# Setup turns of the memory rows and states beside the second to sixth weight block, memory norm and scaled rows in later blocks

**Trace summary.** How to read it: one execution, slowest core, us unless ns; L and a number is a source line. 1 busy time by engine, 2 the same in 40 slices (tenths; PEclk the granted TensorE clock), 3 DMA queues, 4 the chain that set the end, 5 groups by cost and what they waited for, 6 DMA issues and landing times.

```text
span 1484.9 us, 28518 instructions
## 1 busy us (share of the span) xinstructions
PE 1406.3 (95%) x11130; PEld 1338.0 (90%) x11130; DVE 922.6 (62%) x1773; ACT 596.9 (40%) x1033; POOL 197.3 (13%) x244
## 2 busy tenths in 40 slices
PE   6999898899999999999999898889999999999997
PEld 5799896799999999999987777777899999999997
DVE  5589957656653665366876666666766536643662
ACT  4645566534321222123556454554443312221322
POOL 3144304140000000000300422220200000000001
PEclk9899999999999999999999999999999999999999
DMA  8121323133322223322322433333323222232222
GB/s 236 43 58 58 100 82 97 54 110 105 97 87 86 86 85 89 96 83 64 102 84 73 134 117 93 94 96 87 110 80 96 86 86 86 89 93 88 83 69 71
DMA packets 223217, 134.90 MB, mean 91 GB/s; under 512 B 7739, under 2 KB 216336, under 8 KB 223063
## 3 DMA queue, kind: packets, MB, share of 16 engines
q1 hardware_dynamic: 214687, 111.32, 26.0%
q0 software_dynamic: 7840, 21.89, 4.8%
q10 hardware_dynamic: 584, 0.23, 0.1%
HBM read 126.19 MB, written 7.85 MB: 90 GB/s over the span
## 4 chain that ended last, share of the span: by engine, by line
PE 75%; DVE 14%; ACT 6%; issue 3%; ACTq 1%; DMA 0%; DVEq 0%
PE acc L541 62%; PE acc L725 3%; PE psX L675 2%; ACT w_hi L1168 2%; DVE softmax_stats L2110 1%; PE psT L675 1%; DVE conv_out L1741 1%; PE psX L553 1%; DVE w_lo L1643 1%; ACT exps L1505 1%; DVE root_row L1666 1%; DVE xa_lo L1678 1%; DVE psX L2108 1%; PE acc L553 1%; DVE turned L1654 1%
## 5 line engine op out<-in xcount | busy, mean ns | idle before, releaser
L541 PE MATMUL acc<-xa_hi,w_hi 128*128 128x272 f32 x1760 | 370.1, 292 | 5.4 <-DVE w_lo L1643 5.4
L541 PE MATMUL acc<-xa_hi,w_lo 128*128 128x272 f32 x1760 | 365.2, 289 | 0.0
L541 PE MATMUL acc<-xa_lo,w_hi 128*128 128x272 f32 x1760 | 364.2, 288 | 0.0
L1168 ACT ACTIVATE w_hi<-w_raw 128x1024 fp32r<-128x1024 f32 (+1 forms) x202 | 206.7, 1023 | 336.8 <-PE acc L541 304.1
L1643 DVE TENSOR_TENSOR w_lo<-w_raw,w_hi 128x1024 fp32r<-128x1024 f32 (+1 forms) x202 | 242.0, 1198 | 84.7 <-ACT w_hi L1168 83.0
L541 PEld LDWEIGHTS acc<-xa_hi,w_hi 128*128 128x128 f32 x1760 | 277.6, 189 | 11.3 <-DVE w_lo L1643 5.9
L541 PEld LDWEIGHTS acc<-xa_lo,w_hi 128*128 128x128 f32 x1760 | 277.9, 189 | 0.0
L541 PEld LDWEIGHTS acc<-xa_hi,w_lo 128*128 128x128 f32 x1760 | 276.1, 190 | 0.0
L541 PE MATMUL acc<-xb_hi,w_hi 128*128 128x272 f32 x896 | 194.5, 298 | 2.0 <-DVE xb_lo L2056 2.0
L541 PE MATMUL acc<-xb_hi,w_lo 128*128 128x272 f32 x896 | 185.6, 289 | 0.0
L541 PE MATMUL acc<-xb_lo,w_hi 128*128 128x272 f32 x896 | 185.0, 288 | 0.0
(11 more groups left out here) (340 smaller groups left out, 1990.1 us busy)
## 6 DMA issues: line engine op xcount, KB each, us to landing
w_raw<-in_w_up SPq DMA_DIRECT2D x88, 512.0 KB, 3.7
w_raw<-in_w_down SPq DMA_DIRECT2D x32, 512.0 KB, 3.8
w_raw<-in_w_in_a SPq DMA_DIRECT2D x14, 512.0 KB, 4.5
w_raw<-in_w_down SPq DMA_DIRECT2D x16, 384.0 KB, 3.4
w_raw<-in_w_kv SPq DMA_DIRECT2D x12, 512.0 KB, 3.8
k_pages<-in_cache_k POOLq DMA_DIRECT2D x96, 64.0 KB, 2.2
v_pages<-in_cache_v SPq DMA_DIRECT2D x96, 64.0 KB, 2.1
w_raw<-in_w_mem_kv SPq DMA_DIRECT2D x8, 512.0 KB, 3.8
```

The lines of the kernel that those rows point to most:

```text
L541: last = nc.tensor.matmul(acc[slot][:, c, 0:n], w, x[:, k, c * n:(c + 1) * n], start=(k == 0 and q == 0), stop=(k == kb - 1 and q == 2))
L1168: nc.scalar.activation(whi[:, slot % 2, 0:n], wraw[:, slot, 0:n], ACT.Copy).then_inc(w_hi_ready, 1)
```

**Starting point.**

- time, median of 3 runs: 1485.71 us (1484.7 to 1486.16)
- the profiled execution's own time: 1486.6 us
- its span: 1484.9 us
- TensorE (PE) busy: 1406.3 us, 95%
- VectorE (DVE) busy: 922.6 us, 62%
- ScalarE (ACT) busy: 596.9 us, 40%
- GpSimd (POOL) busy: 197.3 us, 13%
- mean granted TensorE clock: 0.986 of full

**Task.**

```python
# first layer, type A
h = rms(x, norm_mix[l])
a, g, mq = split(h @ w_in_a[l], [C_A, 2 * C_A])          # 768, 768, 256 columns
c = causal_dwconv(a * sigmoid(g), conv_a_prev[l], conv_a_w[l], conv_a_b[l])   # width 31
c = silu(layernorm(c, ln_a_g[l], ln_a_b[l]))
x = x + concat([c, mem_attend(rms(mq), mem_k[l], mem_v[l])]) @ w_out_a[l]
# both layers
k, v = split(rms(mem_prompt, norm_mem[l]) @ w_mem_kv[l], 2)      # mem_prompt: 256 x 1024
k = rms(k)                                                       # by head
gate, val = split(rms(x, norm_ffn[l]) @ w_up[l], 2)
x = x + (gelu(causal_dwconv(gate, ffn_prev[l], width 3)) * val) @ w_down[l]
```

**Modification.** The turns are no longer one block of work behind block 1. TensorE turns the FFN state beside chunks 4 and 6 of block 1, the memory rows beside every second chunk of block 2, the convolution state beside chunks 2 to 7 of block 3, and sums the squares of the memory beside chunks 0 to 3 of blocks 4 and 5. ScalarE empties the banks and takes the squares in the matching iterations; the root of the memory norm is taken in iteration 5. The 16 high halves (ScalarE) and 16 low halves (VectorE) of the scaled memory rows come in pairs at the ends of iterations 6 to 13. The turned memory rows move to another place in memory, where they last until then. VectorE's tap count in iteration 2 is 8 where it was 5.

```diff
--- before.py
+++ after.py
@@ -159,7 +159,8 @@
         cs, e = place("fold_scaled", [P, NSA], at=e)
         assert e <= endW
 
-        kTs, _ = place("k_pages_t", [P, DB * PAST], at=cursor[0])
+        k0 = cursor[0]
+        kTs, _ = place("k_pages_t", [P, DB * PAST], at=k0)
         memk, _ = place("mem_k", [P, 2, MC, MEM])
         memv, _ = place("mem_v", [P, 2, MB, MW])
         regC = cursor[0]
@@ -177,7 +178,7 @@
         crow, e2 = place("conv_state_rows", [4 * (TAPS - 1), 2, CA], at=w0 + 12 * T)
         assert e2 <= endW
         e1 = max(e1, eC)
-        memT, _ = place("mem_t", [P, KD, MEM], at=e1)
+        memT, _ = place("mem_t", [P, KD, MEM], at=k0)
         cu_hi, e2 = place("glu_hi", [P, CEXT], F32R, at=e1)
         cu_lo, e2 = place("glu_lo", [P, CEXT], F32R, at=e2)
         mT, e3 = place("mem_mix", [P, MC, T], at=e1)
@@ -612,31 +613,46 @@
 
             mm_step(0, 0, xa_hi, xa_lo, ready=xa_ready(0))
             model_square_sum("n0")
-            mm_step(1, 1, xa_hi, xa_lo)
-            pe.wait_ge(ld_mem, 16)
-            for j in range(4):
-                b = setup_bank(10 + j)
+            def turn_ffn_state(g):
+                if g == 0:
+                    pe.wait_ge(ld_state, 32)
+                b = setup_bank(10 + g)
+                for j in range(11):
+                    c = g * 11 + j
+                    last = nc.tensor.transpose(b[:, j * 32:(j + 1) * 32], frow[:, c * P:(c + 1) * P], ident[0:32, 0:32])
+                last.then_inc(setup_filled, 1)
+
+            def turn_memory_rows(j):
+                if j == 0:
+                    pe.wait_ge(ld_mem, 16)
+                b = setup_bank(12 + j)
                 for cc in range(2):
                     for m in range(MB):
                         last = nc.tensor.transpose(b[:, (cc * MB + m) * P:(cc * MB + m + 1) * P],
                                                    mnat[:, m, (2 * j + cc) * P:(2 * j + cc + 1) * P], ident)
                 last.then_inc(setup_filled, 1)
-            pe.wait_ge(ld_state, 32)
-            for j in range(CC):
-                b = setup_bank(14 + j)
+
+            def turn_conv_state(j):
+                b = setup_bank(16 + j)
                 for g in range(2):
                     last = nc.tensor.transpose(b[:, g * 120:(g + 1) * 120], crow[0:120, g, j * P:(j + 1) * P],
                                                ident[0:120, 0:120])
                 last.then_inc(setup_filled, 1)
-            for g in range(2):
-                b = setup_bank(20 + g)
-                for j in range(11):
-                    c = g * 11 + j
-                    last = nc.tensor.transpose(b[:, j * 32:(j + 1) * 32], frow[:, c * P:(c + 1) * P], ident[0:32, 0:32])
-                last.then_inc(setup_filled, 1)
-            pe.wait_ge(turned, RT["n0"] + 1)
-            for c in range(KD):
-                square_sum(SQ["mem"] + c, psX, ones[:, :], MEM, first=(c == 0), final=(c == KD - 1))
+
+            def setup_beside(s, k):
+                if s == 1 and k in (4, 6):
+                    turn_ffn_state((k - 4) // 2)
+                if s == 2 and k % 2:
+                    turn_memory_rows(k // 2)
+                if s == 3 and k >= 2:
+                    turn_conv_state(k - 2)
+                if s in (4, 5) and k < 4:
+                    c = (s - 4) * 4 + k
+                    if c == 0:
+                        pe.wait_ge(turned, RT["n0"] + 1)
+                    square_sum(SQ["mem"] + c, psX, ones[:, :], MEM, first=(c == 0), final=(c == KD - 1))
+
+            mm_step(1, 1, xa_hi, xa_lo, hooks=lambda k: setup_beside(1, k))
 
             def conv_tail():
 
@@ -665,8 +681,9 @@
                     pe.wait_ge(cu_l, j + 1)
                     if j >= 2:
                         pe.wait_ge(taps_summed, j - 1)
+                    elif j == 0:
+                        pe.wait_ge(setup_drained, 22)
                     else:
-                        pe.wait_ge(setup_drained, 22)
                         pe.wait_ge(turned, RT["mem"] + 1)
                 pe.wait_ge(diag_ready, u + 1)
                 for q, (d, x) in enumerate(((0, cu_hi), (0, cu_lo), (1, cu_hi))):
@@ -677,6 +694,7 @@
                 last.then_inc(diag_used, 1)
 
             def beside(s, k):
+                setup_beside(s, k)
                 if k == 3 and s - 1 in tiles:
                     tile_hook(s - 1)
                 todo = side_units(s)
@@ -1255,7 +1273,7 @@
                         act.wait_ge(diag_used, NPT * j)
                     nc.scalar.activation(cu_hi[:, :], uext[:, j, 0:CEXT], ACT.Copy).then_inc(cu_h, 1)
                     if j == 0:
-                        act.wait_ge(setup_drained, 20)
+                        act.wait_ge(setup_drained, 22)
                         act.wait_ge(taps_lo, 1)
                 return todo
 
@@ -1277,38 +1295,41 @@
                     nc.scalar.activation(stile[:, :], gtile[:, :], ACT.Sigmoid).then_inc(sig_ready, 1)
                 if s in tiles:
                     tile_sq(s)
+                for c in range(4 * (s - 3), 4 * (s - 3) + 2) if s in (3, 4) else ():
+                    square(memT[:, c, :], MEM)
                 split_hi(s + 2)
-                todo = conv_parts(s)
-                if s in tiles:
-                    tile_end(s)
-                diagonals(todo)
-                if s == 1:
-                    for jj in range(4):
-                        act.wait_ge(setup_filled, 11 + jj)
-                        nc.scalar.activation(memT[:, 2 * jj:2 * jj + 2, :], psT[:, jj % 2, :].rearrange("p (c n) -> p c n", n=MEM),
-                                             ACT.Copy).then_inc(setup_drained, 1)
-                    act.wait_ge(setup_drained, 14)
-                    for c in range(2):
-                        square(memT[:, c, :], MEM)
-                    for jj in range(CC):
-                        act.wait_ge(setup_filled, 15 + jj)
-                        nc.scalar.activation(uext[:, jj, CEXT:].rearrange("p (b t) -> p b t", t=SEXT)[:, :, 0:TAPS - 1],
-                                             psT[:, jj % 2, 0:240].rearrange("p (b t) -> p b t", t=TAPS - 1), ACT.Copy
-                                             ).then_inc(setup_drained, 1)
+                if s == 0:
                     for g in range(2):
-                        act.wait_ge(setup_filled, 21 + g)
+                        act.wait_ge(setup_filled, 11 + g)
                         for l in range(2):
                             ins = nc.scalar.activation(
                                 stT[:, l * FC + g * 11:l * FC + (g + 1) * 11, :],
                                 psT[:, g, 0:352].rearrange("p (j r) -> p j r", r=32)[:, :, l * 16:(l + 1) * 16], ACT.Copy)
                         ins.then_inc(setup_drained, 1)
-                    for c in range(2, KD):
-                        square(memT[:, c, :], MEM)
+                if s == 1:
+                    for jj in range(4):
+                        act.wait_ge(setup_filled, 13 + jj)
+                        nc.scalar.activation(memT[:, 2 * jj:2 * jj + 2, :], psT[:, jj % 2, :].rearrange("p (c n) -> p c n", n=MEM),
+                                             ACT.Copy).then_inc(setup_drained, 1)
+                    act.wait_ge(setup_drained, 16)
+                if s == 2:
+                    for jj in range(CC):
+                        act.wait_ge(setup_filled, 17 + jj)
+                        nc.scalar.activation(uext[:, jj, CEXT:].rearrange("p (b t) -> p b t", t=SEXT)[:, :, 0:TAPS - 1],
+                                             psT[:, jj % 2, 0:240].rearrange("p (b t) -> p b t", t=TAPS - 1), ACT.Copy
+                                             ).then_inc(setup_drained, 1)
+                todo = conv_parts(s)
+                for c in range(4 * (s - 3) + 2, 4 * (s - 3) + 4) if s in (3, 4) else ():
+                    square(memT[:, c, :], MEM)
+                if s == 5:
                     root(MEM)
-                    for l in range(2):
-                        for c in range(KD):
-                            nc.scalar.activation(mg_hi[l][:, c, :], memT[:, c, :], ACT.Copy,
-                                                 scale=pcol("norm_mem", 8 * l + c)).then_inc(mg_h, 1)
+                if s in tiles:
+                    tile_end(s)
+                diagonals(todo)
+                for x in range(2 * (s - 6), 2 * (s - 5)) if 6 <= s < 14 else ():
+                    l, c = divmod(x, KD)
+                    nc.scalar.activation(mg_hi[l][:, c, :], memT[:, c, :], ACT.Copy,
+                                         scale=pcol("norm_mem", 8 * l + c)).then_inc(mg_h, 1)
             def memory_keys_out(l):
                 act.wait_ge(mk_T, l + 1)
                 if l:
@@ -1818,6 +1839,12 @@
             link(nc.vector.tensor_copy(taps[:, :, :], pT[:, w0_:w0_ + TAPS * CC].rearrange("p (k c) -> p c k", c=CC)))
             settle()
             dve.wait_ge(zeroed, 2)
+            def memory_low(s):
+
```

(28 more changed lines are left out.)

**Forecast.** The prediction took TensorE, busy 95% of the span, to bound the kernel. It set 11.2 us freed against 8.5 us given back, a gain of 2.7 us, so 1483.0 us, between 1478.0 and 1488.0.

**Outcome.** New time over old: 1.0084, so slower.

| | before | after |
|---|---|---|
| time, median | 1485.84 us (4 runs) | 1498.35 us (4 runs, 1497.19 to 1499.43) |
| span of the profiled execution | 1484.9 us | 1496.4 us |
| TensorE busy | 1406.3 us, 95% | 1406.5 us, 94% |
| mean granted clock | 0.986 | 0.984 |

The kernel became slower: ratio 1.0084, 95% interval 1.0069 to 1.0098, 12.5 us. The forecast was 1483.0 us with a range of 1478.0 to 1488.0, so the time lies outside it and on the other side.

The account below looks back on a forecast made before the run.

Parts of the forecast that it names:

- TensorE frees 7.2 us when the setup moves beside the blocks: Between weight blocks 1 and 2: 17.1 us of setup, less 9.9 us of matmul time moved into blocks 1 to 5.
- the stall for the first GLU chunk at block 4: In 73.7 to 83.5 us: 2.4 us TensorE idle and some 1.6 us lower clock, about 4 us freed.
- 1 us where block 4 waits for the first squares: At block 4: a cost of 1 us for waiting on the first squares.
- 2 us for the root of the memory norm, inserted at block 5: At block 5: a cost of 2 us where the root is now inserted.
- 1 to 2 us of TensorE stall in each of three pairs of blocks, 4 us in all: Blocks 6 to 13: VectorE's scaled rows wait for ScalarE's copies, delaying evictions and splits; cost 4 us.
- 1.5 us in the query tiles: In the query tiles, where VectorE is on the chain: a cost of 1.5 us.
- The strongest way to the other side: VectorE's lateness carries between pairs, stalls halve the clock: price 15 us, about 1489.5 us; slower by over 0.2%: chance 0.17.

**Why the prediction was wrong.**

The main cause of the 12.5 us is a loop. In blocks 6 to 13 ScalarE's copies of the scaled memory rows stand behind its tap diagonals, which wait for TensorE. So VectorE waited 13.5 us for the copies and formed each GLU product (value half times sigmoid of the gate half) late. GpSimd's sample taps (the convolution of the sample tokens), which start with that product, then ran beside VectorE's next taps and drew them out, and the lateness was handed on from pair of blocks to pair. Taking either half away ends the loop. With the copies issued ahead of the diagonals the changed kernel took 1484.35 us instead of 1498.35; with the wait left in (11.4 us of it) but GpSimd's sample taps left out it took 1483.21; the same leaving out in the kernel before gave 1485.94 against 1485.57, no clear difference.

Point by point:

- *TensorE frees 7.2 us when the setup moves beside the blocks, 11.2 us with the stall for the first GLU chunk at block 4.* Right in sum. When VectorE took block 5 out of PSUM, with the last square sums paid, the new kernel was 11.0 us ahead of the old one. In the profiled executions it was already 1.2 us ahead at block 0, before the change begins, so 9.8 us are the change's; the forecast's terms gave 10.2 for that point (11.2 less the 1 us for the first squares). But the stall went only by half: TensorE still waited 1.28 us at block 4, where it had waited 2.4. Three taps of VectorE ahead of it took 5.25 us beside GpSimd's sample taps; without these they took 2.31 and the stall was gone.
- *1 us where block 4 waits for the first squares.* 1.3 us in the trace.
- *2 us for the root of the memory norm, inserted at block 5.* Too small. From block 5's eviction to block 6's the kernel took 13.4 us where it took 9.6 before. TensorE stood still for 1.96 us, as foreseen, but in the 7 us from 87 to 94 us the granted clock was 0.76, its lower level of 1.2 GHz for about half of them, and groups of six matmuls took up to 1.36 us instead of 0.75. That part is not in every execution: in the profiled ones with the scaled rows moved behind the GLU product, and without the sample taps, the clock stayed at 1.00 behind the same stall, and the same step took 11.9 us.
- *1 to 2 us of TensorE stall in each of three pairs of blocks, 4 us in all.* This is the step that failed. The mechanism was named rightly: copies behind the diagonals, VectorE without slack, the GLU half late. But from block 6 to block 12 the kernel took 71.2 us where it took 57.4, so the term was 13.8 us. The sum priced no lengthening of VectorE's other instructions and let each pair begin anew. In the trace two taps and a weight split at block 8 took 5.6 us beside GpSimd's taps where they had taken 4.2 before; TensorE waited 0.6, 3.5 and 3.6 us at blocks 8, 10 and 12 in turn, and behind each of the two long waits the clock went down again (0.76 from 131 to 138 us, 0.72 from 156 to 162 us). Without the sample taps the same stretch took 62.0 us, so the term was 4.6 us, close to the forecast's 4; with the copies issued first it took 59.9 us.
- *1.5 us in the query tiles, the two blocks of memory queries.* Blocks 12 to 14 took 28.9 us instead of 24.1, 4.8 us. Part of it stays when either half of the loop is taken away: with the copies issued first they still took 26.5 us, without the sample taps 26.3.
- *The strongest way to the other side: lateness that carries from pair to pair, with a clock that halves behind each stall, 1489.5 us.* That is what happened, but dearer. It was priced at 15 us of loss against a gain of 11.2; the four terms above measured 1.3 + 3.8 + 13.8 + 4.8 = 23.7 us, against a gain of 11.1 (the 9.8 and the 1.3 for the first squares), which leaves 12.6 us of loss. The forecast gave "slower" a chance of 0.17.

What could have been seen beforehand: GpSimd starts on the GLU product, and in the old trace its first product of 2.2 us fell mostly into the 1.6 us that VectorE idled before the next eviction. With the sample taps left out of the old kernel VectorE waited 1.6 to 1.8 us for TensorE ahead of the evictions of blocks 7, 9 and 11, with them 0.25 us or not at all: the collision was there, paid out of idle time. The change moved that start without touching GpSimd, and filled the idle time.

The Trainium skill, on the page "SBUF — State Buffer" in the section "Who interferes with whom", states that a VectorE instruction with two SBUF inputs contends with a GpSimd instruction that reads SBUF. The Trainium skill says on the same page, in the section "Summary: rules for kernel authors", that the second of two such instructions to issue blocks fully until the first finishes. The trace fits: a tap that began at 116.98 us beside a GpSimd product running from 116.39 to 118.56 ended at 119.11 us, 0.55 us behind that product's end, and the next tap ended 0.55 us behind the end of GpSimd's next sum (120.75 against 120.20 us). A tap alone takes about 0.7 us; without the sample taps two such taps took 1.40 us together. The eviction from PSUM, with one SBUF input, took 0.73 us beside the same product, and 0.72 us in the kernel before.

Left open: how much of the loss is the GLU product's own lateness and how much the collision cannot be written as a sum, since either experiment ends the loop as a whole. Leaving out the sample taps also gave VectorE back more (5.6 us to 2.6 for two taps and a weight split) than the later start had added (4.2 to 5.6), so it is not shown that the later start alone was enough. With ScalarE's order left as it was and the GLU product put ahead of VectorE's pair of scaled rows the time was 1488.09 us, but VectorE's wait fell to 5.4 us there as well.
